# A hybrid attention layer: the low queries of the stick-breaking heads meet all 128 rows of the stacked keys, and VectorE copies the turned shares

## The diff under test

The low queries are multiplied with all 128 rows of the stacked keys, which adds the product of low queries and low keys to the scores. The copies of the turned shares go from ScalarE to VectorE, and the orders of both engines are rearranged around them: `high("v_m0")` and the first value copy on ScalarE, `low("k_m1")` and the taps of key tile 1 on VectorE change places.

```diff
--- before.py
+++ after.py
@@ -634,8 +634,7 @@
                 for n in range(2):
                     keys = slice(HALF * n, HALF * n + HALF)
                     pe.matmul(bank(4 + n), q_hi[:, h, :], k[:, keys], start=True, stop=False)
-                    pe.matmul(bank(4 + n), head_part(qs_lo, h)[:, h, :], head_part(k, h)[:, keys], start=False,
-                              stop=(n == 0))
+                    pe.matmul(bank(4 + n), qs_lo[:, h, :], k[:, keys], start=False, stop=(n == 0))
                 pe.matmul(bank(5, P, HALF - P), identb[:, :], maskb[:, :], start=False, stop=True).then_inc(z_done, 1)
 
             def sb_turn(h, part):
@@ -1069,10 +1068,6 @@
                     act.wait_ge(t_done, 2 * h)
                 func(beta[:, :], z, ACT.Sigmoid, scale=DA ** -0.5).then_inc(b_ready, 1)
 
-            def sb_turned(h, part):
-                act.wait_ge(t_done, 2 * h + part + 1)
-                func(share_of(h)[:, HALF * part:HALF * part + HALF], bank(6), ACT.Copy).then_inc(t_copied, 1)
-
             def copy_values(p, n, t):
                 name = f"v_m{p}_{t}"
                 act.wait_ge(pj_done, G[name] + 1)
@@ -1104,30 +1099,22 @@
             high("q_m0")
             sb_keep(1)
             turned_shares(1)
-            sb_turned(0, 0)
-            sb_turned(0, 1)
+            high("v_m0")
             sb_beta(1)
-            high("v_m0")
             sb_keep(2)
-            sb_turned(1, 0)
             conv_first("k", 0)
-            sb_turned(1, 1)
             sb_beta(2)
             conv_first("q", 0)
             conv_first("q", 1)
             sb_keep(3)
-            sb_turned(2, 0)
-            act.wait_ge(mem_sums_done, 1)
-            sb_turned(2, 1)
             sb_beta(3)
-            copy_values(0, 0, V_ORDER[0])
             conv_sigmoid("k", 0)
             conv_first("k", 1)
-            sb_turned(3, 0)
+            act.wait_ge(mem_sums_done, 1)
+            copy_values(0, 0, V_ORDER[0])
             conv_sigmoid("q", 0)
             conv_sigmoid("q", 1)
             copy_values(0, 1, V_ORDER[1])
-            sb_turned(3, 1)
             high("k_m1")
             for n, t in enumerate(V_ORDER[2:4]):
                 copy_values(0, n + 2, t)
@@ -1392,6 +1379,12 @@
                 dve.tensor_tensor(beta[:, 0:S - 1], beta[:, 0:S - 1], keep_of(h)[:, 1:S], ALU.mult
                                   ).then_inc(a_ready, 1)
 
+            def sb_turned(h, part):
+                dve.wait_ge(t_done, 2 * h + part + 1)
+                if part == 0:
+                    dve.wait_ge(a_ready, h + 1)
+                dve.tensor_copy(share_of(h)[:, HALF * part:HALF * part + HALF], bank(6)).then_inc(t_copied, 1)
+
 
             sb_scan(0)
             sb_share(0)
@@ -1401,21 +1394,29 @@
             conv_scale("k", 0)
             low("q_m0")
             sb_scan(1)
+            sb_turned(0, 0)
+            sb_turned(0, 1)
             sb_share(1)
             low("v_m0")
+            sb_turned(1, 0)
             sb_scan(2)
+            sb_turned(1, 1)
             conv_scale("q", 0)
             sb_share(2)
             conv_scale("q", 1)
             conv_taps("k", 0)
+            sb_turned(2, 0)
             sb_scan(3)
+            sb_turned(2, 1)
             conv_scale("k", 1)
             sb_share(3)
             conv_taps("q", 0)
             conv_taps("q", 1)
             conv_gate("k", 0)
+            sb_turned(3, 0)
+            low("k_m1")
+            sb_turned(3, 1)
             conv_taps("k", 1)
-            low("k_m1")
             dve.wait_ge(av_done, H)
             dve.tensor_copy(os_[:, :, :].rearrange("p h e -> p (h e)"), bank(7)).then_inc(os_ready, 1)
```

## The computation

```python
def stick_breaking_attention(q, k, v):
    """q,k,v: (B,S,H,d) f32. A[t,s] = beta_ts * prod_{s<j<t}(1-beta_tj), s<t; out = sum_s A v."""
    B, S, H, d = q.shape
    scale = d ** -0.5
    outs = []
    for blk in range(S // Q_BLOCK):
        t0 = blk * Q_BLOCK
        t1 = t0 + Q_BLOCK
        qb, kb, vb = q[:, t0:t1], k[:, :t1], v[:, :t1]
        z = jnp.einsum("bthd,bshd->bhts", qb, kb) * scale
        strict = jnp.arange(t1)[None, :] < (t0 + jnp.arange(Q_BLOCK))[:, None]
        sp = jax.nn.softplus(z)
        log_beta = z - sp
        log_1m = jnp.where(strict, -sp, 0.0)
        suffix = lax.cumsum(log_1m, axis=3, reverse=True) - log_1m
        a = jnp.where(strict, jnp.exp(log_beta + suffix), 0.0)
        outs.append(jnp.einsum("bhts,bshd->bthd", a, vb))
    return jnp.concatenate(outs, axis=1)
...
def reference(x, mem, g_pre, w_in, ...):
    h = rmsnorm(x, g_pre)
    u = h @ w_in
    ...
    y_m = ...   # mLSTM, 4 heads x 128, with a causal convolution on q and k
    h_s = stick_breaking_attention(q_s, k_s, v_s)      # 4 heads x 64
    y_s = head_rmsnorm(h_s, g_sb_head) * jax.nn.silu(z_s)
    y_c = ...   # memory cross-attention, 4 heads x 64
    y = jnp.concatenate([y_m, y_s, y_c], axis=-1) @ w_out
    return x + rmsnorm(y, g_post)
```

## The kernel as it stood

| what | before |
|---|---|
| time, median of 3 (lowest to highest) | 245.14 us (244.67 to 245.21) |
| time of the profiled execution | 245.16 us |
| its span, slowest core | 243.4 us |
| TensorE products busy | 234.2 us, 96% |
| TensorE weight loads busy | 208.1 us, 85% |
| VectorE busy | 152.6 us, 63% |
| ScalarE busy | 121.2 us, 50% |
| granted TensorE clock, all cores | 0.991 to 0.999 |

### One profiled run, no edit

One profiled execution on the slowest core, in us unless ns is written; L12 is line 12 of the kernel. 1 busy time (PEld: TensorE's weight loads), 2 busy tenths in 40 slices (PEclk: granted clock), 3 DMA queues, 4 the chain that ended last, 5 costly groups with the idle time before them and its releaser, 6 DMA issues.

```text
span 243.4 us, 3721 instructions; the slowest of 8 cores (242.1 to 243.4 us)
## 1 busy us (share of the span) xinstructions
PE 234.2 (96%) x1501; PEld 208.1 (85%) x1501; DVE 152.6 (63%) x231; ACT 121.2 (50%) x165; POOL 22.9 (9%) x34
## 2 busy tenths in 40 slices
PE   7999999998999999999999999999999999999990
PEld 7758899998988777988799999888889899998860
DVE  0477739348999639266978497449887993213413
ACT  3566796336573394255362882314437738440321
POOL 4000000000000000000000000000000006995000
PEclk9999999999999999999999999999999999999999
DMA  6999999996015730000196134700293799700002
GB/s 176 291 324 320 325 332 345 323 310 206 0 33 128 221 137 0 3 0 0 24 283 215 48 124 136 211 1 3 58 269 121 209 265 287 176 0 3 0 0 86
DMA packets 9664, 36.48 MB, mean 150 GB/s; under 512 B 1072, under 2 KB 3632, under 8 KB 7088
## 3 DMA queue, kind: packets, MB, share of 16 engines
q1 hardware_dynamic: 9360, 36.09, 48.8%
q10 hardware_dynamic: 288, 0.16, 0.3%
HBM read 34.68 MB, written 0.52 MB: 145 GB/s over the span
## 4 chain that ended last, share of the span: by engine, by line
PE 90%; DMA 5%; DVE 2%; SPq 1%; ACT 1%; issue 1%; DVEq 0%
PE ps L503 66%; DMA x_raw<-in_x_t 5%; PE ps L657 3%; PE ps L753 3%; PE ps L900 2%; PE ps L908 2%; PE ps L668 2%; PE ps L649 1%; PE ps L637 1%; PE ps L672 1%; PE ps L741 1%; PE ps L636 1%; SPq L385 1%; PE ps L701 1%; SPq L384 1%; DVE ht L1207 1%
## 5 line engine op out<-in xcount | busy, mean ns | idle before, releaser
L503 PE MATMUL ps<-ht,w 128*128 128x512 f32 x288 | 71.6, 398 | 0.7 <-ACT ht L935 0.5
L503 PE MATMUL ps<-w,ht 128*128 128x256 f32 (+1 forms) x480 | 71.8, 307 | 0.0
L503 PEld LDWEIGHTS ps<-w,ht 128*128 128x128 f32 x480 | 64.7, 191 | 3.8
L503 PEld LDWEIGHTS ps<-ht,w 128*128 128x128 f32 x288 | 52.3, 188 | 13.5 <-issue 1.9
L935 ACT ACTIVATE w<-w_raw_S 128x2048 fp32r<-128x2048 f32 (+2 forms) x18 | 27.5, 1528 | 15.1 <-DMA w_raw_S<-in_w_in 7.2
L1218 DVE TENSOR_TENSOR w<-w_raw_S,w 128x2048 fp32r<-128x2048 f32 x12 | 27.5, 2291 | 10.5 <-ACT w L935 9.8
L503 PE MATMUL ps<-wvs,ht 128*128 128x264 f32 x192 | 24.1, 286 | 0.8 <-DVEq L1264 0.8
L503 PEld LDWEIGHTS ps<-wvs,ht 128*128 128x128 f32 x192 | 23.6, 188 | 1.0 <-DVEq L1264 1.0
L935 ACT ACTIVATE sb_room<-ps 128x1024 f32<-128x1024 f32 (+1 forms) x16 | 12.6, 812 | 22.5 <-PE ps L649 16.2
L472 POOL TENSOR_TENSOR w<-w_raw_S,w 128x512 fp32r<-128x512 f32 x4 | 5.0, 1291 | 198.9 <-ACT w L935 198.9
L1207 DVE SCALAR_TENSOR_TENSOR ht<-x_raw,pt,ht 128x1024 fp32r<-128x1024 f32 (+1 forms) x9 | 10.4, 1164 | 12.4 <-ACT ht L935 12.4
(11 more groups left out here) (226 smaller groups left out, 311.6 us busy)
## 6 DMA issues: line engine op xcount, KB each, us to landing
w_raw_S<-in_w_in SPq DMA_DIRECT2D x10, 1024.0 KB, 7.1
x_raw<-in_x_t SPq DMA_DIRECT2D x7, 512.0 KB, 11.0
w_raw_S<-in_w_mem_kv SPq DMA_DIRECT2D x2, 1024.0 KB, 19.2
xr<-in_x SPq DMA_DIRECT2D x2, 1024.0 KB, 27.9
xr<-in_x SPq DMA_DIRECT2D x1, 2048.0 KB, 19.7
w_raw_K<-in_w_in SPq DMA_DIRECT2D x2, 1024.0 KB, 9.5
w_raw_T<-in_w_in SPq DMA_DIRECT2D x2, 1024.0 KB, 7.6
x_raw<-in_w_out SPq DMA_DIRECT2D x2, 1024.0 KB, 7.7
```

The source lines that it names most:

```text
L503: last = pe.matmul(dst, stat(i, k), move(j, k), start=(n == 0), stop=(n == 3 * KT - 1))
```

## Timing with the edit

New time over old: 0.9891, so faster.

| what | before | after |
|---|---|---|
| time, median | 244.99 us (5 runs) | 242.56 us (5 runs) |
| ratio to before | | 0.9891, 95% interval 0.9877 to 0.9906 |
| span of the profiled slowest core | 243.4 us | 240.5 us |
| TensorE products busy | 234.2 us | 231.2 us |
| VectorE busy | 152.6 us | 157.4 us |

One run of the changed kernel took 272.33 us, with the granted clock of one die at 0.81 to 0.84; it counts in the median (the other four lie between 241.95 and 242.62 us, with a median of 242.37) and is left out of the ratio. The granted clock of the profiled run was 0.993 to 0.998 on all cores, as before, so the gain is not a matter of the clock.

The account below looks back on a forecast made before the run. The prediction took TensorE to bound the kernel where the change acts: 245.14 us, less 2.6 for exposed weight loads, plus 0.3 for new waits, gives 242.8 us, 8 times in 10 between 242.1 and 244.3 us.

Parts of the forecast that it names:

- That TensorE sets the time there: From 86 us on, at the stick-breaking heads' scores, the chain of waits is TensorE alone, 96% busy; only its savings count.
- The exposed loads: Weight loads around each 64-row product in the scores do not overlap products; removing this saves 2.6 to 2.8 us over four heads.
- The price of the added rows: In the scores, 128-row products of the low queries take 0.23 us each; four products and the mask take 0.98 us a head.
- The copies: Moving eight copies from ScalarE to VectorE, 0.68 us per such read of PSUM, brings nothing alone: ScalarE's copies held nobody up.
- new waits on VectorE's order: TensorE waits for late VectorE work, at the last shares (slack 1.7 us) and the last copy: 0.3 us, 0 to 1.
- The slower end: Rows unrelated to exposed loads, no gain; copies behind scans and lowerings cost some 0.3 us at several turns: 246.0 us; slower 0.05.

## Afterwards

### Why the prediction was right

The changed kernel took 242.56 us against 244.99 (ratio 0.9891, interval 0.9877 to 0.9906); 242.8 us was predicted, with 242.1 to 244.3 us as its range. The main cause of the gain is that weight loads of TensorE which stood in the open now lie under products. They had stood in the open wherever TensorE went from 128-row to 64-row weights or back, which was four times in each head's scores (into the first 64-row product, back, in again, and back for the mask). The four heads' scores took 6.79 us and take 4.10; 2.69 us went there, and the stretch from the first score to TensorE's last product became 2.62 us shorter.

| kernel | us | ratio to before (95% interval) | four heads' scores, us | first score to last product, us |
|---|---|---|---|---|
| before | 244.99 | | 6.79 | 150.77 |
| both edits | 242.56 | 0.9891 (0.9877 to 0.9906) | 4.10 | 148.15 |
| 128 rows for the low queries alone | 242.27 | 0.9891 (0.9875 to 0.9908) | 4.13 | 148.09 |
| copies on VectorE alone | 245.04 | 0.9996 (0.9971 to 1.0021) | 6.78 | 150.85 |
| 64-row products side by side | 243.55 | 0.9945 (0.9930 to 0.9959) | 5.25 | 149.24 |
| all four products 64 rows | 243.13 (before: 245.17) | 0.9914 (0.9891 to 0.9938) | 5.13 | 149.07 |

In the last row the kernel before was measured anew, on the same chip as that kernel.

Point by point:

- **That TensorE sets the time there.** The prediction read it from a chain of waits that was TensorE alone from the first scores on. It held: after the change the chain is the same, and the 2.69 us saved in the scores came out as 2.62 us on the way to the last product.
- **The exposed loads.** The prediction took the idle time between loads around the 64-row product for loads that could not overlap, and summed 0.65 us a head by the loads, up to 0.69 by the products. Measured was 0.67, and with the 128 rows alone, the copies left on ScalarE, the kernel took 242.27 us. It did not say whether the 64 rows or the change of rows was to blame. The change is: with the two 64-row products side by side half of the exposed loads went under products (1.54 us saved), and with all four products at 64 rows, with different weights side by side, only the load at entry and the mask's stayed in the open. The Trainium skill, TensorEngine Tiling (Array Packing), section Key Properties, says that a change of tiling mode drains TensorE; its section Available Configurations lists 128 rows and 64 rows as different modes. The traces agree as far as they show it: in head 1 of the kernel before, the load at the first change began at 94.31 us, 0.07 us before the chain has the product before it end (94.38), while after the change the load in its place began at 92.94 us, 0.40 us before such an end (93.34).
- **The price of the added rows.** The prediction put a 128-row product of the low queries at 0.23 us, no more than any other. That held. A 64-row load takes 0.18 us and a 128-row one 0.19, and a 512-column product takes 0.23 us with either. So the added product of low queries with low keys costs nothing. The Trainium skill, TensorE: Matmul & The Clock Gate, section LDWEIGHTS (loading the stationary operand), says that a load's time goes by columns, not by rows; the 0.18 and 0.19 us agree. By its formula a load of 128 columns would take 0.107 us, an estimate from that page; the mask's bf16 load of 0.10 us is near it, the loads of the scores are not.
- **The copies.** The prediction gave them no gain, and they had none: alone they left the time at 245.04 us (0.9996). It also put 0.3 us of new waits on VectorE's order; this is the one mis-sized term, as TensorE has no wait behind the first score in the trace. Without it the sum would have been 242.5 us. The reasons given for it were wrong in part. The prediction set TensorE's lead of 2.6 us against the slack of 1.7 us before the first turn of the last head; with the 128 rows alone this slack was still 1.73 us, since the shares came earlier too. It also counted four copies ahead of the last shares, where the order has six. It is the copies, in their new place and order, that took slack: 0.71 us were left with the copies alone and 0.44 us with both edits. The last copy, which stands behind a lowering of 2.3 us, was done 0.23 us before the values' products began, 0.32 us before the change: near, but in time. In the medians the kernel with both edits is 0.3 us above the one with the 128 rows alone; their ratios to the kernel before are the same, so this says nothing.
- **The slower end.** The prediction's way to 246.0 us was that the rows had nothing to do with the loads and that the copies made TensorE wait. Neither came: the loads are hidden with 128 rows throughout, and TensorE waited for no copy.

### What to carry to other kernels

Where TensorE is the bound, look at the spacing of its products, and at the idle time of its weight loads, at places where products with 64 and 128 rows alternate. Here each change cost 0.19 us between products of 512 columns (0.42 us instead of 0.23) and 0.09 us at the mask's. If the other rows hold data that may be multiplied too, use them all; if not, put products with the same number of rows side by side. Before work is moved off an engine, ask whether anyone waits for it: eight copies taken from ScalarE brought nothing, since the chain never went through them, and alone they used up 1.0 of the 1.7 us by which VectorE was early for the last head.

### What the hardware showed that was not expected

The products of the memory group's scores use 64 rows, and heads alternate between the lower and the upper 64. The timeline of weight loads of the kernel after shows the eight loads at a stretch, with the idle time only where 64 rows begin and end:

```profile
79.57 0.73 PEld L680 LDWEIGHTS ps<-k_c,q_c 64*128 64x128 f32 x8 [0.22 <-issue]
80.64 1.69 PEld L503 LDWEIGHTS ps<-ht,w 128*128 128x128 f32 x8 [0.33 <-issue]
```

Eight loads of 0.18 to 0.19 us each, 1.5 us in sum, were busy for only 0.73 us together, so they overlapped each other. Alternating halves is not needed for that: in the same kernel sixteen 128-row loads for the memory group's values, 0.19 us each and 3.0 us in sum, were busy for 1.98 us. The memory group's products also show that going from one half to the other does not expose a load; the two idle times stand where the count of rows changes. The experiments touched one half at a time within a head; what alternating halves would bring in the scores was not tried.

The mask's load also starts 0.27 us late where all rows are 128, after loads of another type (bf16 after fp32r); whether the type is the cause was not tested. It costs nothing there, because 0.10 us of load fit under a product of 0.23 us. An idle gap before a load is thus no proof of an exposed one: the spacing of the products decides, 0.07 us for the mask's product then and 0.16 where the rows changed.
